# Row-major order in the last blocks of the output and down projections, six transpose banks after the first norm, and the last norm on one engine

### Which function is being tuned?

```python
mix = concat([y_a, y_b, y_c, y_d]) @ w_out            # (256, 2048) @ (2048, 2048)
x = layer_norm(ALPHA * x + (1 + gt1) * mix, ln1_g, ln1_b)
h = x * (1 + sc2) + sh2
gate, up = split(h @ w_up, (D_FF, D_FF))              # D_FF = 5632
f = silu(causal_dwconv(gate, conv_w, conv_b)) * up
x = layer_norm(ALPHA * x + (1 + gt2) * (f @ w_down), ln2_g, ln2_b)   # the output
```

### What was edited?

In the last output block the last two chunks, and in the last down block the last three, are multiplied first for t = 0 and then for t = 1, with a semaphore `row0_done` between; VectorE's work on t = 0 waits for that semaphore instead of for the whole block. The split of chunk `N0_UP + AHEAD - 1` moves from before the norm to behind the sixth `h` tile. The transposes use six banks (the four `M` and `G[2]`, `G[3]`), and the eighth group is issued behind the first chunk of the up projection. In the last norm all four pieces run wholly on VectorE, t = 0 first. TensorE's hardware loop over the down blocks becomes straight code.

```diff
--- before.py
+++ after.py
@@ -298,7 +298,7 @@
         x1_done = sem("x1_done")
         conv_cp, g_pre, g_sig = sem("conv_cp"), sem("g_pre"), sem("g_sig")
         f_hi, f_lo = sem("f_hi"), sem("f_lo")
-        out_ready, out_sent, scaled = [sem("out_ready0"), sem("out_ready1")], sem("out_sent"), sem("scaled")
+        out_ready, out_sent, row0_done = [sem("out_ready0"), sem("out_ready1")], sem("out_sent"), sem("row0_done")
         dve_own, zeroed, evac_lora, rw_flip = sem("dve_own"), sem("zeroed"), sem("evac_lora"), sem("rw_flip")
 
 
@@ -428,7 +428,7 @@
                     sp.dma_start(LN2B[:, :], ln2_b[0, :].partition_broadcast(P)).then_inc(ln2_in, 16)
             ov = out.rearrange("a (t p) d -> (a p) t d", p=P)
             for n in range(4):
-                t, cols = 1 - n // 2, slice(n % 2 * (D // 2), (n % 2 + 1) * (D // 2))
+                t, cols = n // 2, slice(n % 2 * (D // 2), (n % 2 + 1) * (D // 2))
                 sp.wait_ge(out_ready[t], n % 2 + 1)
                 sp.dma_start(ov[:, t, cols], X1[:, t, cols]).then_inc(out_sent, 16)
             sp.wait_ge(out_sent, 64)
@@ -496,11 +496,6 @@
             last_parts(0, range(RING, 8))
             with pool.Fori(1, UP_MODS) as i:
                 last_parts(i, range(8))
-
-            for n in range(2):
-                cols = slice(n * (D // 2), (n + 1) * (D // 2))
-                pool.wait_ge(scaled, n + 1)
-                pool.tensor_tensor(X1[:, 1, cols], X1[:, 1, cols], LN2B[:, cols], ALU.add).then_inc(out_ready[1], 1)
 
 
         @block.scalar
@@ -1216,15 +1211,19 @@
 
 
             for b in range(N_OUT_BLOCKS):
-                for j in range(CH_IN):
+                last = b == N_OUT_BLOCKS - 1
+                for j in range(CH_IN - last):
                     split_lo(N0_OUT + b * CH_IN + j + AHEAD)
                     if b == 0 and j == 3:
                         y_tiles((6, 7))
-                dve.wait_ge(w_used, N0_OUT + (b + 1) * CH_IN)
                 dve.wait_ge(gb_act, 4)
                 dve.wait_ge(lnp_in, 64)
                 at = slice(b * 512, (b + 1) * 512)
                 for t in range(2):
+                    if last and t == 0:
+                        dve.wait_ge(row0_done, 1)
+                    else:
+                        dve.wait_ge(w_used, N0_OUT + (b + 1) * CH_IN)
                     mark(dve.tensor_tensor(ZT1[:, :], G[2 * (b % 2) + t][:, :], GB1[:, at], ALU.mult))
                     settle()
                     mark(dve.scalar_tensor_tensor(X1[:, t, at], XR[:, t, at], ALPHA, ZT1[:, :], ALU.mult, ALU.add))
@@ -1260,10 +1259,12 @@
                     dve.wait_ge(zn_pe, kt // 2 + 1)
                 if kt >= 4:
                     dve.wait_ge(h_lo, KT + kt - 3)
-                dve.tensor_scalar(HTMP[:, kt % 4, :], M[kt // 2 % 4][:, (kt % 2) * T:(kt % 2) * T + T],
+                dve.tensor_scalar(HTMP[:, kt % 4, :], (M + [G[2], G[3]])[kt // 2 % 6][:, (kt % 2) * T:(kt % 2) * T + T],
                                   SCG[:, kt:kt + 1], SHB[:, kt:kt + 1], ALU.mult, ALU.add).then_inc(h_new, 1)
                 if kt >= 2:
                     h_split(kt - 2, KT)
+                if kt == 5:
+                    split_lo(N0_UP + AHEAD - 1)
                 if kt in EARLY:
                     split_lo(N0_UP + AHEAD + EARLY.index(kt))
             h_split(KT - 2, KT)
@@ -1337,8 +1338,11 @@
                     n = N0_DOWN + b * CH_DOWN + j
                     split_lo(n + AHEAD)
                 at = slice(b * 512, (b + 1) * 512)
-                dve.wait_ge(w_used, N0_DOWN + (b + 1) * CH_DOWN)
                 for t in range(2):
+                    if b == N_DOWN_BLOCKS - 1 and t == 0:
+                        dve.wait_ge(row0_done, 2)
+                    else:
+                        dve.wait_ge(w_used, N0_DOWN + (b + 1) * CH_DOWN)
                     mark(dve.tensor_tensor(ZT2[:, :], G[2 * (b % 2) + t][:, :], GB2[:, at], ALU.mult))
                     settle()
                     mark(dve.scalar_tensor_tensor(X1[:, t, at], X1[:, t, at], ALPHA, ZT2[:, :], ALU.mult, ALU.add))
@@ -1355,20 +1359,17 @@
             mean, rstd = (lambda t: MV[:, 4 * t:4 * t + 1]), (lambda t: MV[:, 4 * t + 3:4 * t + 4])
             dve.wait_ge(ln_var, 4)
             halves = [slice(0, D // 2), slice(D // 2, D)]
-            for t in (1, 0):
+            for t in (0, 1):
                 for n in range(2):
                     x1 = X1[:, t, halves[n]]
                     mark(dve.scalar_tensor_tensor(x1, x1, mean(t), LN2G[:, halves[n]], ALU.subtract, ALU.mult))
-                    if t == 1 and n == 0:
+                    if t == 0 and n == 0:
                         for tt in range(2):
                             dve.wait_ge(ln_std, 3 + tt)
                             mark(dve.reciprocal(rstd(tt), MV[:, 4 * tt + 2:4 * tt + 3]))
                     settle()
-                    if t == 1:
-                        dve.tensor_scalar(x1, x1, rstd(t), None, ALU.mult).then_inc(scaled, 1)
-                    else:
-                        dve.scalar_tensor_tensor(x1, x1, rstd(t), LN2B[:, halves[n]], ALU.mult, ALU.add)\
-                            .then_inc(out_ready[0], 1)
+                    dve.scalar_tensor_tensor(x1, x1, rstd(t), LN2B[:, halves[n]], ALU.mult, ALU.add)\
+                        .then_inc(out_ready[t], 1)
 
 
         @block.tensor
@@ -1386,10 +1387,10 @@
                     ins = mm(o, wl, HHI[:, kt, :], stop=stop)
                 return ins
 
-            def tm(s, kk, kt, banks, start, stop, ahi=None, alo=None):
+            def tm(s, kk, kt, banks, start, stop, ahi=None, alo=None, ts=range(2)):
 
                 ahi, alo = (HHI, HLO) if ahi is None else (ahi, alo)
-                for t in range(2):
+                for t in ts:
                     lh, ll = (a[:, kt, t * P:(t + 1) * P] for a in (ahi, alo))
                     mm(banks[t][:, :], lh, WHI[:, s, kk, :], start=start)
                     mm(banks[t][:, :], lh, WLO[:, s, kk, :])
@@ -1758,16 +1759,32 @@
             gate_rows(ACC)
             w_out_chunks(0, (6, 7))
             for b in range(1, N_OUT_BLOCKS):
-                w_out_chunks(b, range(CH_IN))
+                w_out_chunks(b, range(CH_IN - 2 * (b == N_OUT_BLOCKS - 1)))
+            for t in range(2):
+                for j in range(CH_IN - 2, CH_IN):
+                    pe.wait_ge(lo_done, N0_UP - CH_IN + j + 1)
+                    for kk in range(2):
+                        kt = 2 * j + kk
+                        ins = tm(j % RING, kk, kt, out_pair(N_OUT_BLOCKS - 1), False, kt == KT - 1, ts=[t])
+                    if t == 1:
+                        ins.then_inc(w_used, 1)
+                if t == 0:
+                    ins.then_inc(row0_done, 1)
             pe.wait_ge(gb_act, 4)
-            for r in range(8):
+            turn_banks = M + [G[2], G[3]]
+
+            def x_tiles(r):
                 pe.wait_ge(zn_done, 2 + 2 * (r // 4))
-                if r >= 4:
-                    pe.wait_ge(h_new, KT + 2 * (r - 3))
+                if r >= 6:
+                    pe.wait_ge(h_new, KT + 2 * (r - 5))
                 for q in range(4):
                     kt, t = 2 * r + q // 2, q % 2
-                    ins = pe.transpose(M[r % 4][:, q * P:(q + 1) * P], X1[:, t, kt * P:(kt + 1) * P], IDENT)
+                    ins = pe.transpose(turn_banks[r % 6][:, q * P:(q + 1) * P], X1[:, t, kt * P:(kt + 1) * P], IDENT)
                 ins.then_inc(zn_pe, 1)
+
+            pe.wait_ge(evac[1], EV1[1])
+            for r in range(7):
+                x_tiles(r)
 
             def up_block(i, first=False):
                 for half in range(2):
@@ -1780,6 +1797,8 @@
                             kt = 2 * j + kk
                             ins = fm(j % RING, kk, kt, out_pair(half), kt == 0, kt == KT - 1)
                         ins.then_inc(w_used, 1)
+                        if first and half == 0 and j == 0:
+                            x_tiles(7)
 
             up_block(0, True)
             with pe.Fori(1, UP_MODS + 2) as i:
@@ -1789,18 +1808,27 @@
             with pe.Fori(UP_MODS + 2, N_UP) as i:
                 up_block(i)
             pe.wait_ge(f_lo, N_UP - 1)
-            with pe.Fori(0, N_DOWN_BLOCKS // 2) as i:
-                for bb in range(2):
-                    pe.wait_ge(evac[bb], i * 2 + EV2[bb])
-                    for j in range(CH_DOWN):
-                        n = bb * CH_DOWN + j
-                        pe.wait_ge(lo_done, i * (2 * CH_DOWN) + (N0_DOWN + n + 1))
-                        if bb == 0 and 2 * j + 2 > FT - 4:
-                            pe.wait_ge(f_lo, N_UP)
-                        for kk in range(2):
-                            kt = 2 * j + kk
-                            ins = tm(n % RING, kk, kt, out_pair(bb), kt == 0, kt == FT - 1, FHI, FLO)
-                        ins.then_inc(w_used, 1)
+            def down_chunk(i, bb, j, ts=range(2)):
+                n = bb * CH_DOWN + j
```

(19 more changed lines are left out.)

### What does the profiler show before the change?

The page is one execution under the profiler, slowest core; times in us unless marked ns, Lnnn a source line. Parts: engine busy times, 40 slices in busy tenths (PEclk is TensorE's granted clock), DMA queues, the critical chain, the costliest instruction groups (busy, mean ns, idle before and its releaser), DMA issues.

```text
span 1432.5 us, 23097 instructions
## 1 busy us (share of the span) xinstructions
PE 1331.2 (93%) x8833; PEld 1211.6 (85%) x8833; DVE 975.0 (68%) x1266; ACT 538.7 (38%) x765; POOL 158.4 (11%) x223
## 2 busy tenths in 40 slices
PE   1989879999899999997999999999999999999994
PEld 1878779889797677787999999999999998888883
DVE  5776787787779877658877787556555554545545
ACT  1000533332433434434444343534444453333331
POOL 4332111101011111002710100000000000000001
PEclk9899999999999999998999999999999999999997
DMA  9999875666567665763587877555565647665561
GB/s 358 385 384 374 299 274 166 221 189 199 160 203 265 214 198 207 278 202 105 172 278 254 303 249 256 176 170 183 176 188 164 204 152 228 245 195 191 183 199 59
DMA packets 142879, 318.98 MB, mean 223 GB/s; under 512 B 12142, under 2 KB 19680, under 8 KB 141792
## 3 DMA queue, kind: packets, MB, share of 16 engines
q1 hardware_dynamic: 114528, 213.23, 45.6%
q0 software_dynamic: 28288, 104.89, 21.0%
HBM read 315.98 MB, written 2.10 MB: 222 GB/s over the span
## 4 chain that ended last, share of the span: by engine, by line
PE 74%; DVE 14%; DMA 8%; issue 2%; ACT 1%; POOL 0%; DVEq 0%; SPq 0%; ACTq 0%; POOLq 0%
PE G L1377 65%; PE M L1377 8%; DVE ACC L836 5%; DMA MODA<-in_w_mod_dram 5%; DVE WLO L816 2%; DMA RAW<-in_w_in_dram 2%; DMA RAW<-in_w_out_dram 1%; PE M L1541 0%; ACT WHI L521 0%; DVE SC L1113 0%; DVE X L1361 0%; DVE X L1370 0%; DVE SM L1111 0%; PE M L1645 0%; DVE SM L1125 0%
## 5 line engine op out<-in xcount | busy, mean ns | idle before, releaser
L1377 PE MATMUL G<-HHI,WHI 128*128 128x256 f32 (+1 forms) x1744 | 503.8, 289 | 0.0
L1377 PE MATMUL G<-HLO,WHI 128*128 128x256 f32 (+1 forms) x1744 | 495.8, 284 | 0.0
L1377 PE MATMUL G<-HHI,WLO 128*128 128x256 f32 (+1 forms) x1744 | 495.7, 284 | 0.0
L1377 PEld LDWEIGHTS G<-HHI,WHI 128*128 128x128 f32 (+1 forms) x1744 | 336.4, 193 | 4.3 <-issue 3.7
L1377 PEld LDWEIGHTS G<-HLO,WHI 128*128 128x128 f32 (+1 forms) x1744 | 336.4, 193 | 0.5 <-issue 0.5
L1377 PEld LDWEIGHTS G<-HHI,WLO 128*128 128x128 f32 (+1 forms) x1744 | 335.9, 193 | 0.0
L816 DVE TENSOR_TENSOR WLO<-RAW,WHI 128x1024 fp32r<-128x1024 f32 x182 | 221.2, 1222 | 165.5 <-ACT WHI L521 161.8
L821 DVE TENSOR_TENSOR WLO<-RAW,WHI 128x1024 fp32r<-128x1024 f32 x174 | 217.6, 1270 | 140.1 <-ACT WHI L527 140.0
L521 ACT ACTIVATE WHI<-RAW 128x1024 fp32r<-128x1024 f32 x182 | 192.0, 1059 | 206.3 <-PE G L1377 168.5
L527 ACT ACTIVATE WHI<-RAW 128x1024 fp32r<-128x1024 f32 x174 | 179.9, 1054 | 185.2 <-PE G L1377 151.1
L836 DVE SCALAR_TENSOR_TENSOR ACC<-MODR,SM,ACC 128x1024 f32<-128x1024 f32 x118 | 150.7, 1277 | 17.2 <-DMA MODR<-in_w_mod_dram 14.7
(11 more groups left out here) (276 smaller groups left out, 1385.0 us busy)
## 6 DMA issues: line engine op xcount, KB each, us to landing
RAW<-in_w_up_dram SPq DMA_DIRECT2D x176, 512.0 KB, 4.4
MODR<-in_w_mod_dram POOLq DMA_DIRECT2D x160, 512.0 KB, 5.8
RAW<-in_w_in_dram SPq DMA_DIRECT2D x88, 512.0 KB, 5.9
RAW<-in_w_down_dram SPq DMA_DIRECT2D x88, 512.0 KB, 4.3
MODA<-in_w_mod_dram POOLq DMA_DIRECT2D x32, 512.0 KB, 13.8
RAW<-in_w_out_dram SPq DMA_DIRECT2D x32, 512.0 KB, 4.7
X<-in_x_dram SPq DMA_DIRECT2D x2, 1024.0 KB, 9.3
XR<-in_x_dram POOLq DMA_DIRECT2D x2, 1024.0 KB, 8.5
```

Of the source, the lines that this page charges most:

```text
L1377: return pe.matmul(out_, l, r, start=start, stop=stop, skip_group_check=True)
```

### What were the times without the change?

| what | value |
|---|---|
| time, median of 3 runs | 1434.29 us (1432.05 to 1435.09) |
| profiled execution, its own time | 1434.29 us |
| span of its profile | 1432.5 us |
| TensorE busy | 1331.2 us (93%) |
| VectorE busy | 975.0 us (68%) |
| ScalarE busy | 538.7 us (38%) |
| GpSimd busy | 158.4 us (11%) |
| mean granted TensorE clock | 0.973 of full speed |
| chain that ended last | TensorE 74%, VectorE 14%, DMA 8%, issue 2%, ScalarE 1% |

### What happened to the run time?

Run time stayed within half a per cent, down by 0.49%.

| what | before | changed |
|---|---|---|
| time, median of 8 runs each | 1432.55 us (1431.58 to 1435.09) | 1426.91 us (1425.18 to 1429.85) |
| ratio | | 0.9951, 95% interval 0.9936 to 0.9965 |
| profiled execution, its own time | 1434.29 us | 1428.17 us |
| span of its profile | 1432.5 us | 1426.3 us |
| TensorE, VectorE, ScalarE busy | 1331.2, 975.0, 538.7 us | 1330.2, 972.5, 538.7 us |

The kernel is 0.49% faster by the ratio (7.0 us); the two medians differ by 5.6 us. The two traces differ by 6.2 us. They can be cut at two points that both have: the start of VectorE's first operation behind the last product of the output projection, and the same behind the last product of the down projection.

A forecast was written before the change was run, and what follows sets the result against it. TensorE was taken as busy without gaps between the changed places, VectorE's chain as setting the tail. Gains of 4.6 us (tail) and 2.0 us (middle) sum to 6.6 us, giving 1427.7 us, range 1425.0 to 1431.2 us.

The forecast's parts named there:

- 4.6 us in the tail: After the down projection's last product: 5.0 us gained, less perhaps 0.4 us for the changed order and the store.
- 2.0 us in the middle: Around the norm between output projection and up products: earlier up products, partly given back at the fifth up chunk, win 2.0 us.
- row half 0 goes under TensorE: Tail: VectorE's three operations of 0.69 us on row half 0 run under TensorE's products, taking 2.1 us out of the chain.
- two pieces stretched to 2.71 and 3.24 us take 1.28 us once GpSimd is gone: Last norm: second and third scaling pieces shorten, gaining 3.4 us; the first grows from 0.75 to 1.28 us, 0.5 us back.
- 0.4 us less for the changed order and the store: Tail: a possible loss of 0.4 us, lowering its gain from 5.0 to 4.6 us.
- the up products start 3.3 us sooner: Middle: earlier norm work, no transpose stall and last four transposes behind products give 3.3 us, minus 0.5 us for those transposes.
- the deferred split gives about 1 us back: Fifth up chunk: the 1.23 us split makes its split end at 671.5 us, TensorE asking near 670.5: about 1 us lost.
- TensorE is busy without gaps behind: Between the two changed places: TensorE has no gaps, so time won behind the output projection reaches the end in full.
- The way to a slower time: Straight-code down projection: 0.15 us more wait at each of 88 chunks loses 13 us, giving 1441 us; slower by over 0.2%: 0.03.

### Why was the prediction right, and where it missed?

The forecast was 1427.7 us, 6.6 us less than before: 4.6 us in the tail and 2.0 us in the middle. Measured were 1426.91 us at a ratio of 0.9951 (0.9936 to 0.9965), or 7.0 us by the ratio and 6.2 us between the traces: 4.9 us in the tail, 0.9 us in the middle, 0.4 us ahead of both, where such kernels scatter by microseconds. The close number is in part luck: what the change did comes to 5.8 us by its two parts, with the middle at less than half of its forecast, and the forecast started from 1434.29 us, the median of 3 runs, where 8 runs gave 1432.55 us.

The main cause of the gain is the tail, from the last product to the end of the span: 20.9 us before, 16.0 us after. It has two parts, each shown by itself: VectorE works on one row half while TensorE multiplies the other, and GpSimd no longer shuts VectorE out. With only the last norm moved wholly to VectorE the tail was 18.1 us (2.8 us less); with only the row order of the last down block it was 18.9 us (2.0 us less).

- Forecast: row half 0 goes under TensorE: 2.1 us. Right. Its three operations of 0.69 us ran from 1406.22 to 1408.36 us, before the last product.
- Forecast: two pieces stretched to 2.71 and 3.24 us take 1.28 us once GpSimd is gone, and the first grows by 0.5 us. Right in size: 2.8 us net. The forecast spoke of GpSimd adding "on the same tile"; the tile has nothing to do with it. With GpSimd adding on four slots that nothing else touched, two pieces took 3.25 us again and the tail was 20.0 us instead of 16.0 us. The two engines excluded each other for whole instructions: a piece of VectorE begun before GpSimd's operation kept its 1.28 us, a piece with two tensors as inputs begun after it ended 1.07 to 1.09 us behind GpSimd's end, and the piece with one (2.71 us instead of 0.75 us) 0.54 us behind it. The Trainium skill, "SBUF — State Buffer", section "Who interferes with whom", says that a VectorE instruction with two inputs in SBUF and a GpSimd instruction that reads SBUF contend, and that the later one fully blocks; the traces agree for the pieces with two inputs, whichever engine came first.
- Forecast: 0.4 us less for the changed order and the store. Not found; the tail won 4.9 us.
- Forecast: the up products start 3.3 us sooner, less 0.5 us for four transposes that move behind the first chunk. 3.9 us: 10.2 instead of 14.1 us after the output projection. The norm came 2.05 us sooner, the stall of 0.75 us and four transposes went from in front, and the clock was back at full speed 4.7 us after the first transpose instead of 5.6 us.
- Forecast: the deferred split gives about 1 us back at the fifth chunk of the up weights, so that the middle wins 2.0 us. The split, VectorE's work that makes the low part of the weights, was placed rightly: it ended 23.95 us after the output projection, against 24.0 us by the forecast and 24.87 us before the change. TensorE was ready for it at 22.2 us, not at 23.0 us, and stood 1.9 us beyond its usual pace. So the fifth chunk began at 24.1 us instead of 25.7 us: 1.6 us won, where the forecast's own terms (3.3, 0.5 and 1 us) give 1.8 us and not the 2.0 us that it put. VectorE sets this point: in the four kernels with the new middle and its splits left in place the first up product came 9.9 to 10.7 us after the output projection, and the fifth chunk 24.1 us after it each time.
- Forecast: TensorE is busy without gaps behind, so the time won in the middle reaches the end in full. This is the step that failed. Of the 1.6 us 0.7 us were gone at the twelfth chunk, where TensorE stood 0.6 us for a split; before the change it did not wait there. GpSimd is behind it: while it applies the first norm's weight and bias, VectorE's splits take up to 2.2 us instead of 1.2 us. With GpSimd's operations cut to one column that wait went, and the time between the last products of the output and the down projection fell from 763.2 to 762.5 us, 1.6 us under the 764.1 us before the change. Putting the splits earlier took the wait at the fifth chunk away, yet lost it all again at the seventh and twelfth (764.1 us), until GpSimd's work was cut as well: then 761.4 us. Only behind the twelfth chunk the time won reached the end in full: ScalarE's work on each up block was 1.3 us earlier in the changed trace from the second block (731.11 against 729.81 us) to the tenth, and so was the last product (1411.60 against 1410.30 us), 0.9 us of the middle and 0.4 us from ahead of it.
- The way to a slower time, straight code that makes TensorE wait for its instructions, did not come: with the straight code and the row order of the down block alone, the time between the two last products was 764.16 us against 764.14 us before.

The row order in the output block does not pay by itself: without the six banks the time between the two last products was 764.66 us, 0.5 us longer than before. The deferred split made the last four transposes wait 2.08 us, and just behind that wait the clock fell to half, which slowed the first up products by 1.5 us in all. The six banks and the transposes moved behind the first up chunk are what turn it into a gain of 0.9 us. What the middle would bring with the first norm's GpSimd work placed elsewhere was not tried, nor was that on the kernel before, in whose trace TensorE waits for no split there.

### What carries over to other kernels?

Behind the last product every microsecond of the vector work counts, so there look first for pieces that take longer than their twins: 3.24 us against 1.28 us was GpSimd shutting VectorE out, and giving the whole job to the faster engine won 2.8 us though it had more to do. Finish one row half of the last block early, so that its epilogue runs under the other half's products. Where a stage in the middle starts earlier, follow the next ten products' inputs through the engine that prepares them: 3.9 us of earlier start shrank to 1.6 us at the fifth chunk, because VectorE's own order set the pace, and to 0.9 us at the twelfth, because GpSimd slowed VectorE.

### What did the runs show of the hardware?

- VectorE and GpSimd excluded each other for whole instructions. GpSimd's 128 x 1024 addition took 3.24 to 3.31 us in the profile; each of the four seen ended 2.20 to 2.21 us behind the end of the VectorE piece begun before it, so about 1.0 to 1.1 us of its time is waiting. The VectorE piece behind it took 3.24 to 3.25 us, about 2.0 us of it waiting. Both engines' busy times count such waiting.
- The granted clock fell from 1.00 to 0.50 2.2 to 3.7 us after the output projection, with TensorE idle, and came back to full 2.9 us (row order of the down block alone, first transpose at 652.42 us) to 5.6 us (before, at 654.45 us) after the first transpose, with much the same transposes running in all.
- In the kernel with only the row order of the output block an idle time of 2.08 us began about 1 us after the clock had risen. The clock fell to 0.50 again 0.4 us after it had ended, and the first up products ran at half speed for 3.4 us; in the kernel with only the row order of the down block, two idle times of 0.95 and 0.94 us in the same place left it at 1.00.
